# Small matmuls in TensorE's waits, attention in quarter tiles and two more ring pairs, in a kernel of three fused transformer layers on eight cores

### What is the reference?

```python
WINDOW, A_HEAD_DIM, A_Q_HEADS, A_KV_HEADS, D_FF = 128, 64, 16, 4, 4096
# layer 1
k_sh, v_sh = shared_kv(x, positions, kv_w, kv_b)          # x @ kv_w + kv_b, rope on k
q = partial_rope((x @ w_q + b_q).reshape(B, S, 16, 64), pos)
scores = einsum('bnqkgd,bnskd->bnkgqs', q, kb) * 64 ** -0.5    # window of 128 keys back
m = maximum(max(scores, axis=-1), sink)
e = exp(scores - m[..., None])
probs = e / (sum(e, axis=-1) + exp(sink - m))[..., None]
mix = einsum('bnkgqs,bnskd->bqnkgd', probs, vb) @ w_o + b_o
# both layers
x = layer_norm(alpha * x + mix)
x = layer_norm(alpha * x + square(relu(x @ w_up)) @ w_down)
x = x + sigmoid(x @ w_gate + b_gate) * (p @ w_proj)            # embedding gate
```

### What was edited?

- `keep_warm`: on TensorE, n small bf16 matmuls (128 x 192) into a PSUM bank that nobody reads before it is started anew, placed ahead of seven waits of the last layer.
- The scores, the transposes and the products with the values are made in two groups of four heads, in which the two halves of TensorE's rows or columns take turns; the copies of the transposed probabilities are divided between ScalarE and VectorE.
- `own_residual` goes through the tiles in the order 0, 4, 1, 5, ... so that neighbours write different halves of the bank.
- The ring has two more pairs: half of the tile of x, free once `out2` has begun, and one over the workspace `ROOM`, free once the first block's embedding is added. For that the bias rows move from X into the tile of the constants, and the constants still needed then are placed ahead of them.
- Some semaphores of the first norm are merged.

```diff
+    free_at += [ROUNDS["out2"].first + 1, ROUNDS["kv3"].last - 1]
...
+        RING += [X[:, 4:8, :].rearrange("p k t -> p (k t)"), ROOM[:, 0:4, :].rearrange("p k t -> p (k t)")]
...
-                if free_at and handed_over:
+                if slot == len(RING) - 1 and handed_over:
+                    sp.wait_ge(embedded, 3)
+                elif free_at and handed_over:
...
+            def keep_warm(bank, n):
+
+                for _ in range(n):
+                    pe.matmul(PS[:, bank, 0:SEEN], IDENT_B[:], WINDOW_MASK_B[:], start=True, stop=True,
+                              skip_group_check=True)
...
-                for k in range(KD):
+                for k in (0, 4, 1, 5, 2, 6, 3, 7):
...
                 free_back(r)
+                keep_warm(r.banks[0], 12)
                 tokens = back_tokens("emb0")
...
+                    for j in range(2):
+                        for r in range(2):
+                            rows, scores = slice(r * HD, r * HD + HD), scores3(4 * r + 2 * g + j)
+                            for u in range(2):
+                                part = slice(u * OWN, (u + 1) * OWN)
+                                pe.matmul(scores[part, :], QT[rows, 2 * g + j, part], KT[rows, u, :], start=j == 0, stop=False,
+                                          skip_group_check=True)
+                    for i in head_pairs(g):
+                        mm = pe.matmul(scores3(i), IDENT_B[:], WINDOW_MASK_B[:], start=False, stop=True, skip_group_check=True)
+                    mm.then_inc(scored3, 1)
                 bias_own("out3", 2, 0)
                 own_residual(ROUNDS["out3"], own_tokens)
...
+                for g in range(2):
+                    back_bank, own_bank = TURNED3_BANKS[g]
+                    keep_warm((5, 7)[g], (14, 4)[g])
+                    pe.wait_ge(shared3, g + 1)
...
+                keep_warm(1, 4)
+                for g in range(2):
+                    pe.wait_ge(probs_back, g + 1)
+                    pe.wait_ge(probs_own, g + 1)
                     for u in range(2):
...
+                        for values, probs, first in ((KV_BACK, PT_BACK, True), (KV_OWN[0:OWN], PT_OWN[0:OWN], False)):
+                            for r in range(2):
+                                v = slice((2 * u + r) * HD, (2 * u + r + 1) * HD)
+                                mm = pe.matmul(weighed3_sums(g)[r * HD:r * HD + HD, u, :], values[:, v],
+                                               probs[:, g, r, :, u, :], start=first, stop=not first, skip_group_check=True)
+                    mm.then_inc(weighed3, 1)
+                own_blocks("out3", whole("out3"), lambda k: MT[:, k, :], lambda k: pe.wait_ge(mt_ready, 1 if k < 2 else 2), opened=True)
...
             window_attention()
+            keep_warm(6, 6)
             pair_stats(2)
+            keep_warm(6, 14)
             turn_own_norm(2)
+            keep_warm(6, 4)
             mlp1()
+            keep_warm(6, 6)
             pair_stats(3)
```

More of the change, by code:

```diff
@@ L35 @@
 Q_HEADS = 16
-SCORE3_BANKS = (0, 1, 3, 4)
+SCORE3_BANKS = ((0, 1), (3, 4))
+TURNED3_BANKS = ((5, 6), (0, 7))
 POOL_WINDOWS = (2, 4, 8, 16)
@@ L182, in constant_columns @@
         "ident": np.eye(P), "mean": np.ones((P, P)) / D, "one": np.ones((P, P)),
+        "swap": (r + OWN) % P == c, "alpha": ALPHA * np.eye(P), "freq": np.broadcast_to(freq, (P, half)),
         "head_mean": (r // HD == c // HD) / HD,
@@ L190, in constant_columns @@
         "select": select.reshape(P, -1), "inv_window": 1.0 / window,
-        "swap": (r + OWN) % P == c, "alpha": ALPHA * np.eye(P), "freq": np.broadcast_to(freq, (P, half)),
         "count_fix": count_fix.reshape(P, -1), "real": np.broadcast_to(real, (P, T)),
@@ L205 @@
 FIRST_CONSTANTS = 3 * P
+STAGE_CONSTANTS = CONST_AT["head_mean"][0]
 PARAM_WIDTHS = [("norm_g", 8), ("b_f", 1), ("q_norm_g", 1), ("k_norm_g", 1), ("pool_scale", 2), ("b_gates", 2),
@@ L252, in build @@
         SQSUM = sb("SQSUM", [P, T])
-        SQ = sb("SQ", [P, 2, T])
-        MEAN = sb("MEAN", [P, T])
-        MIX = sb("MIX", [P, 2, T])
+        ROOM = sb("ROOM", [P, 5, T])
+        MIX, MEAN, SQ = ROOM[:, 0:2, :], ROOM[:, 2, :], ROOM[:, 3:5, :]
         SMALL = sb("SMALL", [P, 64])
@@ L337, in build @@
             S3 = sb("S3", [P, Q_HEADS // 2, SEEN], F32, sub)
-            PT_BACK, PT_OWN = sb("PT_BACK", [P, 2, 2, 4, OWN], F32, sub), sb("PT_OWN", [P, 2, 2, 4, OWN], F32, sub)
+            PT_BACK, PT_OWN = sb("PT_BACK", [P, 2, 2, 2, 2, OWN], F32, sub), sb("PT_OWN", [P, 2, 2, 2, 2, OWN], F32, sub)
             RING_MORE = sb("RING_MORE", [P, MORE_PAIRS, 2 * D], F32, sub)
@@ L348, in build @@
         HID_BACK, HID_OWN = wide(X, 0), X[:, 2, :]
-        BIAS = X[0:BIAS_ROWS[-1] + 1, 4:8, :].rearrange("p k t -> p (k t)")
+        BIAS = CONST[0:BIAS_ROWS[-1] + 1, STAGE_CONSTANTS:STAGE_CONSTANTS + 2 * D]
         RING = [RING_OWN[:, i, :] for i in range(OWN_PAIRS)] + [W_raw.rearrange("p n d -> p (n d)")]
@@ L368, in build @@
         x_in = [sem(f"x_in{part}") for part in range(X_PARTS)]
-        g_in = sem("g_in")
         c_in, c_rest, out_done = sem("c_in"), sem("c_rest"), sem("out_done")
@@ L381, in build @@
         sq_ready, sq_added = sem("sq_ready"), sem("sq_added")
-        stats_done, sd_ready = sem("stats_done"), sem("sd_ready")
-        rstd_cols, rstd_ready = sem("rstd_cols"), sem("rstd_ready")
+        rstd_step = sem("rstd_step")
         act_own, dve_own = sem("act_own"), sem("dve_own")
@@ L649, in own_parts, with head_pairs, weighed3_sums @@
             return [slice(0, T)] if l == 0 else [slice(0, T // 2), slice(T // 2, T)]
+        def head_pairs(g):
+            return [4 * r + 2 * g + j for r in range(2) for j in range(2)]
         def scores3(i):
-            return PS[:, SCORE3_BANKS[i // 2], i % 2 * SEEN:(i % 2 + 1) * SEEN]
+            bank = SCORE3_BANKS[i % 4 // 2][i // 4]
+            return PS[:, bank, i % 2 * SEEN:(i % 2 + 1) * SEEN]
+        def weighed3_sums(g):
+            return PS[:, 3 + 2 * g:5 + 2 * g, 0:P]
         def own_tile(k):
@@ L664, in _ @@
             sp.dma_start(W_raw[:, 0, :], weights[0]).then_inc(w_in[0], 16)
-            sp.dma_start(PARAM[:, 0:KD], params[:, 0:KD]).then_inc(g_in, 16)
+            sp.dma_start(PARAM[:, 0:KD], params[:, 0:KD]).then_inc(x_in[0], 16)
             for part in range(X_PARTS):
@@ L900, in spread_columns, with spread_rstd @@
                 return mm
-            def spread_rstd(n):
-                pe.wait_ge(rstd_cols, n + 1)
-                spread_columns(RSTD_AT, 6).then_inc(rstd_ready, 1)
+            def spread_rstd():
+                pe.wait_ge(rstd_step, 3)
+                spread_columns(RSTD_AT, 6).then_inc(rstd_step, 1)
+            def keep_warm(bank, n):
+                for _ in range(n):
+                    pe.matmul(PS[:, bank, 0:SEEN], IDENT_B[:], WINDOW_MASK_B[:], start=True, stop=True,
+                              skip_group_check=True)
             def raw_product():
@@ L958, in raw_product @@
                         if i == 3 and k == 3:
-                            spread_rstd(0)
+                            spread_rstd()
                     done.then_inc(block_done, 1)
@@ L963, in raw_product @@
                         pe.wait_ge(sq_added, KD - 1)
-                        norm_columns(SQSUM, 5).then_inc(stats_done, 1)
+                        norm_columns(SQSUM, 5).then_inc(rstd_step, 1)
             def head_norm(i):
@@ L1571, in window_attention @@
                 pe.wait_ge(k_home, 1)
[L1572 to L1575, removed]
+                for g in range(2):
+                    if g:
                         pe.wait_ge(*own_taken("kv3"))
                         pe.wait_ge(*back_taken("kv3"))
[L1578 to L1585, removed]
+                    for j in range(2):
[8 more added lines that the diff above has]
+                    mm.then_inc(scored3, 1)
@@ L1586, in window_attention @@
                 bias_own("out3", 2, 0)
                 own_residual(ROUNDS["out3"], own_tokens)
[L1588 to L1593, removed]
+                for g in range(2):
+                    back_bank, own_bank = TURNED3_BANKS[g]
+                    keep_warm((5, 7)[g], (14, 4)[g])
+                    pe.wait_ge(shared3, g + 1)
+                    for n, i in enumerate(head_pairs(g)):
+                        pe.transpose(PS[:, back_bank, n * P:n * P + P], S3[:, i, 0:P], const("ident"))
+                    for n, i in enumerate(head_pairs(g)):
+                        mm = pe.transpose(PS[0:OWN, own_bank, n * P:n * P + P], S3[:, i, P:SEEN], const("ident"))
@@ L1607, in window_attention @@
-                own_blocks("out3", whole("out3"), lambda k: MT[:, k, :], lambda k: pe.wait_ge(mt_ready, k // 4 + 1), opened=True)
+                        for values, probs, first in ((KV_BACK, PT_BACK, True), (KV_OWN[0:OWN], PT_OWN[0:OWN], False)):
[3 more added lines that the diff above has]
```

(73 more changed lines are left out.)

### What did one profiled run look like?

One profiled execution on the slowest core, in us unless ns is written; L12 is line 12 of the kernel. 1 busy time (PEld: TensorE's weight loads), 2 busy tenths in 40 slices (PEclk: granted clock), 3 DMA queues, 4 the chain that ended last, 5 costly groups with the idle time before them and its releaser, 6 DMA issues.

```text
span 755.7 us, 9442 instructions; the slowest of 8 cores (749.3 to 755.7 us)
## 1 busy us (share of the span) xinstructions
PE 730.6 (97%) x3701; PEld 501.6 (66%) x3701; DVE 363.5 (48%) x511; ACT 299.7 (40%) x563; POOL 236.9 (31%) x194
## 2 busy tenths in 40 slices
PE   7999999999999999999989999999999999989996
PEld 5888888766877887878976666666666465533332
DVE  4484787156467216910125787664555672320002
ACT  4123252266589005122213576764555662301101
POOL 3886567510324675886760000000000000000000
PEclk8999999999999999999999999999999999899999
DMA  8442222310011222332388775554666858699993
GB/s 256 160 136 84 93 103 85 105 37 2 29 56 56 91 84 83 113 117 107 111 251 286 245 245 219 206 205 176 222 226 227 281 210 281 198 339 317 346 348 136
DMA packets 24418, 129.84 MB, mean 172 GB/s; under 512 B 3971, under 2 KB 4659, under 8 KB 12979
## 3 DMA queue, kind: packets, MB, share of 16 engines
q1 hardware_dynamic: 23552, 127.00, 48.8%
q10 hardware_dynamic: 822, 2.23, 1.0%
HBM read 128.91 MB, written 0.26 MB: 171 GB/s over the span
## 4 chain that ended last, share of the span: by engine, by line
PE 89%; ACT 3%; POOL 2%; DVE 2%; DMA 2%; issue 1%; SPq 0%; DVEq 0%; POOLq 0%
PE PS L1286 20%; PE PS L1271 15%; PE PS L829 5%; PE PS L830 5%; PE PS L831 5%; PE PS L869 3%; PE PS L871 3%; PE PS L870 3%; PE PS L957 2%; PE PS L955 1%; PE PS L956 1%; PE PS L1007 1%; PE PS L992 1%; POOL W_lo L715 1%; DMA X<-in_x 1%; PE PS L1030 1%
## 5 line engine op out<-in xcount | busy, mean ns | idle before, releaser
L715 POOL TENSOR_TENSOR W_lo<-W_raw,W_hi 128x1024 fp32r<-128x1024 f32 x61 | 153.5, 2516 | 5.1
L829 PE MATMUL PS<-A,W_hi 128*128 128x512 f32 x184 | 72.0, 391 | 1.4 <-POOL W_lo L715 1.3
L831 PE MATMUL PS<-A,W_hi 128*128 128x512 f32 x184 | 71.6, 389 | 0.0
L830 PE MATMUL PS<-A,W_lo 128*128 128x512 f32 x184 | 71.6, 389 | 0.0
L713 POOL TENSOR_SCALAR W_hi<-W_raw 128x1024 fp32r<-128x1024 f32 x61 | 63.8, 1045 | 0.0
L712 POOL TENSOR_TENSOR HOLD<-HOLD 1x1 f32<-1x1 f32 x61 | 14.7, 241 | 151.9 <-PE PS L1078 63.5
L2620 DVE TENSOR_TENSOR WB_lo<-RING_OWN,WB_hi 128x1024 fp32r<-128x1024 f32 x42 | 50.8, 1223 | 17.6 <-ACT WB_hi L1959 15.6
L1959 ACT ACTIVATE WB_hi<-RING_OWN 128x1024 fp32r<-128x1024 f32 x42 | 43.8, 1043 | 0.0
L829 PEld LDWEIGHTS PS<-A,W_hi 128*128 128x128 f32 x184 | 34.5, 188 | 10.3 <-issue 2.3
L831 PEld LDWEIGHTS PS<-A,W_hi 128*128 128x128 f32 x184 | 34.5, 188 | 7.2
L830 PEld LDWEIGHTS PS<-A,W_lo 128*128 128x128 f32 x184 | 34.6, 188 | 7.0
(11 more groups left out here) (443 smaller groups left out, 1518.7 us busy)
## 6 DMA issues: line engine op xcount, KB each, us to landing
RING_OWN<-in_wide_weights SPq DMA_DIRECT2D x38, 1024.0 KB, 7.0
W_raw<-in_weights SPq DMA_DIRECT2D x61, 512.0 KB, 3.3
RING_LATE<-in_wide_weights SPq DMA_DIRECT2D x21, 1024.0 KB, 8.6
RING_LAST<-in_wide_weights SPq DMA_DIRECT2D x10, 1024.0 KB, 17.0
W_raw<-in_wide_weights SPq DMA_DIRECT2D x7, 1024.0 KB, 6.7
MIXED<-in_wide_weights SPq DMA_DIRECT2D x6, 1024.0 KB, 7.3
RING_MORE<-in_wide_weights SPq DMA_DIRECT2D x6, 1024.0 KB, 15.3
X<-in_x SPq DMA_DIRECT2D x4, 512.0 KB, 9.3
```

The costliest lines, as they stand in the source:

```text
L715: pool.tensor_tensor(W_lo[:, s, :], W_raw[:, r, :], W_hi[:, s, :].bitcast(F32), ALU.subtract).then_inc(w_lo, 1)
L829: pe.matmul(PS[:, bank, :], W_hi[:, slot, w], hi[:, kk, :], start=first, stop=False)
L830: pe.matmul(PS[:, bank, :], W_lo[:, slot, w], hi[:, kk, :], start=False, stop=False)
L831: done = pe.matmul(PS[:, bank, :], W_hi[:, slot, w], lo[:, kk, :], start=False, stop=last)
```

### How fast was the old version?

| what | value |
|---|---|
| time before, median of 3 runs | 769.65 us (769.19 to 772.21) |
| the profiled execution, its own time | 757.51 us |
| its span on the slowest core (core 2) | 755.7 us |
| TensorE busy, share of that span | 97% |
| share of the chain that ended last: TensorE | 89% |
| mean granted clock of TensorE, core 2 | 0.981 |
| keys of the back tokens: 24 products from 637.81 us | 4.50 us on the chain |
| the same form of product, 12 from 644.28 us | 1.43 us on the chain |
| own residual of `down1`, from 708.28 us | 16 instructions, 1.25 us on the chain |
| norm after `out3`: last product of `out3` to first of `up10` | 671.96 to 676.54 us |
| last weight load issued / last product of the gate ends | 716.4 us / 748.90 us |

### Did it help?

The kernel now needs 1.5% less time.

| | before | after |
|---|---|---|
| time, median | 769.42 us (4 runs) | 755.17 us (4 runs) |
| after over before | | 0.985, 95% interval 0.983 to 0.988 |
| profiled execution, span of the slowest core | 755.7 us (core 2) | 746.2 us (core 1) |
| spans of all cores | 749.3 to 755.7 us | 741.1 to 746.2 us |
| mean granted clock, all cores | 0.981 to 0.989 | 0.989 to 0.994 |

The changed kernel is faster by 1.5% (1.2 to 1.7%), by the ratio 11.3 us of 769.4. The two profiled executions took 757.51 and 748.03 us, 9.5 us apart. The ratio leaves out two of its four runs, in which two neighbouring cores of one die had a clearly lower clock, so it is not the ratio of the two medians.

The account below looks back on a forecast made before the run. TensorE was taken to carry the last layer's chain, with the weights' DMA close behind. Savings of 5.5 (attention), 1.5 (keys), 1.3 (after the norm) and 1.2 us (residuals) sum to 9.5 us, giving 760.2 us, range 755.5 to 764.8.

Parts of the forecast that it names:

- Attention: Last layer, first score to first `out3` product, 17.8 us: rearranged value products, scores, copies, residual and bias save 5.5 us together.
- the other terms: Within the attention: earlier scores and divided copies save 2 us, a quicker residual and bias 1 to 1.5 us.
- the floor: Within the attention: the softmax on VectorE and ScalarE limits how far it can shrink; no size given.
- Key products: Last layer, the keys' 24 products: 4.50 us, against 2.86 at the rate of the later 12, saving 1.5 us.
- After the norm: Ten row blocks take 9.79 us against 8.8 at `out3`'s rate, and the transpose was slow too: 1.3 us saved.
- The residuals elsewhere: Residuals in the other three rounds: about 0.6 us each, not all on the path, 1.2 us saved.
- The supply: Weight loads: two more megabytes fetched before 650 us, last load 8 us earlier, about 2 us of slack left.
- The other side: Small matmuls fail to raise the clock and delay successors a microsecond, early loads slow weight splitting; ends near 772 us.

### Why the prediction came out as it did

The forecast was 9.5 us less, 1.2%, with 88% for a gain over 0.5%. Measured was 1.5% less (1.2 to 1.7%); of the 769.65 us from which the forecast started, 0.985 is 758.3 us, inside its range of 755.5 to 764.8 us. The main cause is the rearranged attention: put alone into the old kernel it made the time 4.8 us shorter (766.17 to 761.34 us; 5.0 by the ratio), and the attention itself went from 17.8 to 11.8 us on the chain that ended last. The kept clock in the key products and after the norm is the second part: 2.9 us by the traces.

Step by step:

- **Attention, forecast 5.5 us less; 5.60 on the chain. Right in size, not in each of its terms.** The last probabilities are scaled 7.76 us after the first score instead of 10.88, 3.1 less; transposes and copies take 1.42 us instead of 2.23, 0.8 less (the copies run on two engines at once); the products with the values take 2.94 us instead of 4.66, 1.7 less, where 2.5 was forecast. So the other terms, forecast at 3 to 3.5 us together (earlier scores, divided copies, a quicker residual and bias), came to 3.9, and two misses of opposite sign offset each other; that much of the agreement is luck. The residual was to be quicker and is not on the chain any more at all: the softmax on ScalarE and VectorE, which the forecast named as the floor, runs on the chain from 646.97 to 653.37 us. How much the new order of the scores, the order of the value products and the divided copies are each worth is read from the chain; no run has them apart. For the value products the clock is no rival: in the kernel before each of the eight took about 0.57 us on cores with and without a fall of the clock. The Trainium skill, TensorEngine Tiling (Array Packing), Key Properties, says that different tiles of the array can load weights and multiply in parallel. The trace agrees: 16 score instructions that take turns over four quarters of the array take 0.88 us, where groups of four with one pair of halves took 0.47 us each.
- **How much of it is the clock.** Two cores of the kernel before had no fall in the attention and took 15.8 us; the others took 17.8. So 2 us of the old attention was the fall, and the rearrangement is worth 3.7 us beside it. On a core with the fall the residual at half speed ended at 658.02 us, two microseconds after the first probabilities were there (656.05). With the rearrangement alone all cores took 11.8 us: no fall came into the attention, and the chain runs through the softmax. The small matmuls inside the attention add 0.3 us to it (12.16 against 11.83 us). What they buy there is, as far as one trace shows it, protection: with only the small matmuls left out of the changed kernel, three of eight cores fell to half clock behind the softmax and took 14.4 to 14.8 us. Why they fell there and no core did with the rearrangement alone stays open.
- **Key products, forecast 1.5 us; 1.48. After the norm, forecast 1.3; 1.37.** Right; the 24 key products came down from 4.50 to 3.06 us, where the rate of the later twelve had promised 2.86. The sections of keys and of `out3` with the norm go back to 10.59 and 21.42 us in the median when the small matmuls are left out, and are 9.12 and 20.05 us on every core when they are added alone. Without them not every core fell: three of eight had quick key products, one had quick row blocks.
- **The residuals elsewhere, forecast 1.2 us; 0.5.** Mis-sized: only the one of `down1`, 0.38 us less on the chain (1.25 to 0.87 us), shows, with 0.49 in its whole section. The earlier ones give nothing that the traces show before 630 us.
- **The supply, forecast to be some 2 us ahead at the end; it is about 7.** This step was mis-sized. The last load was to come 8 us earlier, from 743.5 us, 3.6 us ahead of its products. It landed at 742.7 us in the kernel before, 4.4 us ahead (the share of 0.25 from which 743.5 came holds also what the DMA moved after 748 us), and lands at 730.9 us in the changed one, 12 us earlier, while its products start at 738.2 us. The lull of the DMA from 640 to 650 us is gone: 328 GB/s instead of 50 are 2.8 MB more by 650 us, where two were counted. That supply had to be looked at was right: with the 17 old pairs and the rest of the change, TensorE waited for weights up to 3.8 us at the end, 1.9 in the median of the cores, and the time was 0.990 of before.
- **The other side, small matmuls that do not help and delay what follows: it did not come to pass in the whole, but it did in part.** Put alone into the old kernel they gained 2.9 us in two sections and nothing clear of noise in the time (0.999, 0.997 to 1.001). Where TensorE is itself the last in the chain, 14 of them stood on it with 1.61 us on one core, where the clock came back during them, and with 2.35 us on another, all at half clock.

What stays open: the four sections add up to 8.9 us and the profiled executions lie 9.5 us apart, but the ratio of the compared runs says 11.3 (9.5 to 13.2). On the chip where both kernels ran again, 9.2 us in the sections stood beside 9.9 in the times of the four cores with the higher clock. With only the small matmuls the time of a kernel is that of its slowest core, and the two slowest of the trace, cores 3 and 1, took 19.3 and 22.2 us for the attention, which uses up half of the gain of the two sections on core 3 and all of it on core 1; that this is how the whole gain is lost is argued. The spans of all cores in the compared runs average 757.2 us against 758.6 for the kernel before, 1.4 us less, so the average core did gain.

### What carries over to other kernels?

Before filling waits to hold a clock, ask which engine is waited for: filler in front of a wait that TensorE itself ends last is on the chain (1.6 to 2.4 us here), and filler in front of a wait that another engine ends costs nothing only as long as it is done first (a group of four between transposes and value products still cost 0.3 us). Small products of half the rows or columns should be issued so that neighbours use different parts of the array, and the two copies behind them given to two engines. When compute is moved earlier in a stream of weights, check the last load too: without two more buffers, filled while the DMA was idle, TensorE waited 0.1 to 3.8 us for the last weights.

### What did the runs show of the hardware?

- A TensorE that is busy without a gap can still lose its clock. In the kernel before, core 2 was busy for 9.96 of 10 us with a clock of 0.66 (0.50 from 652 to 658 us, 1.2 GHz); with only the small matmuls added, core 1 had 10 of 10 us busy at 0.50. In both, the fall came during the small, partly filled products of the attention.
- In the old kernel and with the attention alone, cores without a fall in the attention mostly had a longer one after the norm: 10.95 to 11.28 us for ten row blocks on nine of ten such cores (10.29 on one), instead of 9.8 to 10.2 on the six with a fall. That is no rule: in the changed kernel without its small matmuls the five cores without a fall in the attention took 9.9 to 10.0, and of the three with one two took 10.5 and one 8.80. With the waits filled it was 8.80 us on every core of three traces; in a fourth, core 1 took 8.97 and cores 5 to 7, of the die with the lower clock, 9.2 to 9.7.
- There is a further level, 0.81, between 1.2 and 2.4 GHz, in stretches in which TensorE is fully busy (on core 2 of the changed kernel, on the chip where both ran again, each two microseconds from 686 to 700 us show 0.81): eight row blocks then take 8.56 us instead of 7.02. The chips differ: the first traces show none of it in the up-projections, those of the other two chips do, on both cores of a neighbouring pair at once, on the other pair of the die at another time or not at all (with the small matmuls left out of the changed kernel, the up-projections took 24.6 us on cores 2 and 3 and 22.0 on cores 0 and 1). The Trainium skill, TensorE: Matmul & The Clock Gate, Seeing it yourself, has a peak-current limiter that takes a whole die to 13/16 of the clock when three of its cores run dense matmuls, and holds it while the load lasts. By the level, 13/16 = 0.8125, the trace agrees; by the extent it does not, and the measurement decides: pairs of cores, and stretches that end while the load goes on (0.81 from 690 to 700 us, 0.99 from 700 to 710 us, on that core 2, with TensorE busy for 10 of 10 us in both).
